# Hybrid encoder step: the two sequences of new tokens as one part of 32 rows, their caches by casting transfers

### What does this kernel compute?

```python
def mlstm_chunk(carry, inp):                     # L = 64 for prompts, one chunk of L = 16 for new tokens
    C, n, m = carry
    ...
    s = jnp.einsum("bthd,bshd->btsh", q, k) * w_intra          # causal within the chunk
    num = jnp.einsum("btsh,bshd->bthd", s, v) + w_state[..., None] * jnp.einsum("bthk,bhkv->bthv", q, C)
    den = jnp.sum(s, axis=2) + w_state * jnp.einsum("bthk,bhk->bth", q, n)
    h = num / jnp.maximum(jnp.abs(den), jnp.exp(-m_t))[..., None]
    C_new = decay[..., None, None] * C + jnp.einsum("bsh,bshk,bshv->bhkv", w_end, k, v)
    n_new = decay[..., None] * n + jnp.einsum("bsh,bshk->bhk", w_end, k)

def band_attention_cached(q, k, v, k_past, v_past, rel_bias):  # 512 cached rows + 16 new ones
    kb = jnp.concatenate([k_past, k], axis=1); vb = jnp.concatenate([v_past, v], axis=1)
    return attend(q, kb, vb, dist, None, rel_bias)

def merge_out(x, h_m, mz, h_a, az, gm, ga, w_bm, w_ba, w_out):
    mix = sigmoid(gm) * ((h_m * silu(mz)) @ w_bm) + sigmoid(ga) * ((h_a * silu(az)) @ w_ba)
    return x + mix @ w_out
```

### What does the change do?

S becomes one part of 32 rows: `T.subs` has one entry, `T.groups` (the two streams) still two. The scans, the attention and the state update still go by stream. A constant `newm` [32 x 34] holds a causal mask that is zero between the streams, and two columns that pick one stream's rows. The one mLSTM chunk of S sums, per head, two products with the values and two with the states, whose queries are copied into zeroed buffers, so that each state meets its own stream's queries. The states have buffers of their own, loaded at the start with n as a 129th column by a transfer, and stored in the same way.

```diff
-            self.subs = [dict(b=bb, t0=0, n=TS, c0=TS * bb) for bb in range(2)]
+            self.subs = [dict(n=2 * TS, c0=0)]
 def m_steps(T):
+    if T.kind == "s":
+        return [[("m_dec", T, 0), ("m_pre", T, 0)], [("m_mask", T, 0), ("m_cd", T, 0)], [], [("m_num", T, 0)], [("m_den", T, 0)],
+                [("m_rho", T, 0)], [("m_hm", T, 0)], [("s_upd", T, 0), ("m_fin", T, 0)], [("s_upd", T, 1)]]
 def cache_steps(T, j):
-    return [[("cache", T, j, tk)] for tk in range(4)]
+    return [[("cache", T, j, tk)] for tk in range(2)]
     # dense_steps
-        outs = new_out_steps(tiles[0], 0) + outs[:3] + new_out_steps(tiles[0], 1) + outs[3:]
+        S = tiles[0]
+        outs = [[("out", S, 0)]] + outs[:4] + [[("out", S, 1)]] + [outs[4] + [("y_store", S)]] + outs[5:]
     # schedule
-            out += interleave([[]] * 8 + m_steps(S) + state_steps(F) + m_steps(F), rest, head)
+            out += interleave([[]] * 2 + state_steps(F) + m_steps(F) + m_steps(S), rest, head)
     # TensorE, m_num
+                        if T.kind == "s":
+                            for gi in range(2):
+                                pe.i.matmul(px[0:L, o0:o0 + 129], lhsT=v3(SW[0:L, :], 4)[:, h, 0:L], rhs=vuS[gi][0:L, h, :], start=(gi == 0), stop=False)
+                            for gi in range(2):
+                                i = pe.i.matmul(px[0:L, o0:o0 + 129], lhsT=qpad[gi][:, h, :], rhs=CdS[gi][:, h, :], start=False, stop=(gi == 1))
+                            continue
     # TensorE, cache: eight transposes from the loaded bfloat16 block, for two blocks of 128 rows
-                    pe.wait_ge(ck_cast, t, j, tk)
+                    pe.wait_ge(ck_in[j], t, j)
     # ScalarE: the cast of the cached values is gone
-                elif name == "cache":
-                    ...
-                    act.i.activation(out=Vc[j][:, tk, :], in_=cst[(4 * j + tk) % 3][:, 512:1024], func=AF.Copy).then_inc(*cv_done.up(t, j, tk))
     # VectorE, cache: the cast of the cached keys is gone; one copy out of the transposes per two blocks
-                    dve.i.tensor_copy(out=ckb[tk % 2], in_=cst[(4 * j + tk) % 3][:, 0:512]).then_inc(*ck_cast.up(t, j, tk))
     # GpSimd
+            for gi in range(2):
+                pool.i.dma_start(out=hist[gi][0:3, :], in_=st_conv[gi]).then_inc(*hist_in.up("all" if gi else 0))
             pool.i.dma_start(out=wg[:], in_=w_g).then_inc(*wg_in.up("all"))
             ...
+                if name == "cache" and not a[0] and not a[1]:
+                    pool.wait_ge(eb_done, 7)
+                    for j in range(2):
+                        pool.i.dma_start(out=v3(kst[j], 4), in_=ck[j].rearrange("(t p) c -> p t c", p=128)).then_inc(*ck_in[j].up(t, j))
+                    pool.wait_ge(xs_done, 1, 3)
+                    for j in range(2):
+                        pool.i.dma_start(out=Vc[j], in_=cv[j].rearrange("(t p) c -> p t c", p=128)).then_inc(*cv_in.up(t, j))
     # SyncE: the states at the start (n as single float32 elements), stored in the same form
+                elif name == "init" and T.kind == "s":
+                    for gi in range(2):
+                        sp.i.dma_start(out=CS[gi][:, :, 0:128], in_=st_C[gi].rearrange("h k v -> k h v")).then_inc(*C_in.up(t, gi, "C"))
+                        sp.i.dma_start(out=CS[gi][:, :, 128:129], in_=st_n[gi].rearrange("h (k o) -> k h o", o=1), allow_slow_non_contiguous=True).then_inc(*C_in.up(t, gi))
-                elif name == "m_dec" and T.kind == "s":
-                    ...
-                    sp.i.dma_start(out=Cfv[:, :, 0:128], in_=st_C[b].rearrange("h k v -> k h v")).then_inc(*C_in.up(t, j))
-                    sp.wait_free(rows_free[t, "n_in", j])
-                    sp.i.dma_start(out=rows[0:4, 0:128], in_=st_n[b]).then_inc(*rows_in.up(t, "n_in", j))
```

More of the change, by code:

```diff
@@ L115, in __init__ @@
         else:
[L116 to L117 removed]
+            self.subs = [dict(n=2 * TS, c0=0)]
+            self.groups = [dict(b=bb, c0=TS * bb, n=TS, zoff=19 * bb, L=TS, subs=[bb], gi=bb) for bb in range(2)]
             self.NT, self.first, self.last = 2 * TS, True, True
@@ L166, in x_scan @@
     for g in range(len(T.groups)):
-        out += [[("scan", T, g)], [("decay", T, g)], [], [("decd", T, g), ("carry", T, g)], [], [("cols", T, g)]]
-    return out
+        out += [[("scan", T, g)], [("decay", T, g)], [], [("decd", T, g), ("carry", T, g)], []]
+    return out + [[("cols", T)]]
 def x_steps(T):
@@ L427, in build_program @@
         R1, R3 = R13[0:4, :], R13[32:36, :]
-        R2rows = sb("R2rows", [36, 512], F32)
-        R2, rows = R2rows[0:4, :], R2rows[32:36, :]
+        R2rows = sb("R2rows", [128, 512], F32)
+        R2, rows = R2rows[0:4, :], [R2rows[32 * i:32 * i + 4, :] for i in (1, 2, 3)]
         scr_n = sb("scr_n", [128, 512], F32)
@@ L551, in build_program @@
         Gext_in = signal("Gext_in", 16)
-        rows_in = signal("rows_in", 16)
-        hist_in = [signal(f"hist_in{i}", 16) for i in range(4)]
+        hist_in = signal("hist_in", 16)
         C_in = signal("C_in", 16)
-        ck_in, cv_in = y_in[0:3], y_in[3:6]
+        ck_in = [signal(f"ck_in{i}", 16) for i in range(2)]
+        cv_in = signal("cv_in", 16)
         acc_full = signal("acc_full")
@@ L693, in cols_full_of, with state_of @@
         def cols_full_of(t):
-            return t, len(tiles[t].groups) - 1
+            return t,
+        def state_of(gi):
+            return (0, 0) if gi else (0, "first")
         def before_probs(T, r, k):
@@ L787, in tensor_program @@
                 if name == "init" and T.kind == "s":
[L788 to L794, removed]
+                    pe.wait_ge(setup_v, "identb")
+                    pe.wait_ge(hist_in, "all")
+                    take("T", head_done, t)
+                    for gi in range(2):
+                        for ch in range(8):
+                            at = 4 * (8 * gi + ch)
+                            i = pe.i.transpose(pT[:, at:at + 3], hist[gi][0:3, ch * 128:(ch + 1) * 128], identb[0:3, 0:3])
+                    i.then_inc(*head_full.up(t))
                 elif name == "x_tr":
@@ L925, in tensor_program @@
                     i.then_inc(*upd_full.up(t, j))
+                elif name == "s_upd":
+                    gi, = a
+                    pe.wait_ge(ktok_done, t, 0)
+                    for hb in range(2):
+                        take(f"X{hb}", C_add, *state_of(gi))
+                    for h in range(4):
+                        px, o0 = pX[h // 2], (h % 2) * 129
+                        i = pe.i.matmul(px[:, o0:o0 + 129], lhsT=ktok[0:32, h * 128:(h + 1) * 128], rhs=vuS[gi][0:32, h, :],
+                                        start=True, stop=True)
+                    i.then_inc(*upd_full.up(*state_of(gi)))
                 elif name == "m_fin":
@@ L933, in tensor_program @@
                     i.then_inc(*hmT_full.up(t, j))
-                    if T.last and (T.kind == "s" or j == T.nsub - 1):
-                        pe.wait_ge(C_add, t, j)
-                        pb = fill((t, "n_out", j), n_done, t, j)
-                        pe.i.matmul(pb[0:4, 0:128], lhsT=Cfv[:, :, 128], rhs=ident_f[:, :], start=True, stop=True).then_inc(
-                            *n_full.up(t, j, "out"))
                 elif name == "score" and T.kind == "p":
@@ L1048, in tensor_program, with of_groups, conv_in @@
                     i.then_inc(*acc_full.up(t, "out", u))
-        def conv_tap_of(T, ch, jt):
-            B = room(T)
-            return [(B.z[:, ch, g["zoff"] + jt:g["zoff"] + jt + g["n"]], slice(g["c0"], g["c0"] + g["n"])) for g in T.groups]
+        def of_groups(T, x):
+            return v3(x[:, 0:32], 2) if T.kind == "s" else x[:, 0:512]
+        def conv_in(T, ch, jt):
+            z = room(T).z[:, ch, :]
+            return v3(z, 2)[:, :, jt:jt + 16] if T.kind == "s" else z[:, jt:jt + 512]
         def scalar_program(act):
@@ L1684, in gpsimd_program @@
                     L = T.subs[j]["n"]
-                    pool.wait_ge(gcols_done, t, len(T.groups) - 1)
+                    pool.wait_ge(gcols_done, t)
                     if T.kind == "s":
-                        pool.wait_ge(n_in, t, j)
-                    elif T.first and j == 0:
+                        pool.wait_ge(head_done, t)
+                        for gi in range(2):
+                            pool.i.memset(qpad[gi], 0.0).then_inc(*qpad_done.up("zero", gi))
+                        pool.wait_ge(C_in, t, 1)
+                        for gi in range(2):
+                            i = pool.i.tensor_tensor(out=CS[gi], in0=CS[gi], in1=bc(B.col[:, gi, 8:12], [128, 4, 129], 2), op=ALU.mult)
+                        i.then_inc(*C_dec.up(t, j))
+                        pool.wait_ge(v_done, t, "mv", 0)
+                        pool.wait_ge(upd_full, *before_m[t, j])
+                        for gi in range(2):
```

(17 more changed lines are left out.)

375 lines of the change are left out of this document (174 added, 201 removed).

### What did one profiled run look like?

One profiled execution on the slowest core, in us unless ns is written; L12 is line 12 of the kernel. 1 busy time (PEld: TensorE's weight loads), 2 busy tenths in 40 slices (PEclk: granted clock), 3 DMA queues, 4 the chain that ended last, 5 costly groups with the idle time before them and its releaser, 6 DMA issues.

```text
span 1731.8 us, 26841 instructions; the slowest of 8 cores (1708.3 to 1731.8 us)
## 1 busy us (share of the span) xinstructions
PE 1396.9 (81%) x7916; PEld 636.4 (37%) x7916; DVE 993.4 (57%) x1809; ACT 814.3 (47%) x1667; POOL 325.0 (19%) x420
## 2 busy tenths in 40 slices
PE   3575667776778988899868987898789889998787
PEld 3232333333333443344323443344334343343333
DVE  3843446923258655774458655865576556834552
ACT  3644525424236445644536444544565455534440
POOL 2111112222001241013202231123111410121011
PEclk9876777988879999899979998899989998999899
DMA  7665443854232354234522353235413451234414
GB/s 173 173 164 129 122 77 73 152 123 167 86 114 73 122 184 157 74 122 147 193 105 74 141 206 127 87 122 198 143 74 123 170 195 60 87 147 137 161 49 170
DMA packets 57140, 225.24 MB, mean 130 GB/s; under 512 B 7292, under 2 KB 11172, under 8 KB 38440
## 3 DMA queue, kind: packets, MB, share of 16 engines
q1 hardware_dynamic: 53256, 205.63, 34.2%
q0 software_dynamic: 3744, 17.90, 7.1%
HBM read 209.63 MB, written 40.17 MB: 144 GB/s over the span
## 4 chain that ended last, share of the span: by engine, by line
PE 51%; DVE 17%; issue 12%; ACT 10%; DMA 5%; POOL 3%; DVEq 1%; SPq 0%; ACTq 0%; POOLq 0%
PE ps_pB L830 7%; PE ps_pA L830 5%; PE ps_pB L1020 4%; PE ps_pA L1020 4%; PE ps_pTG L1047 3%; PE ps_pTG L1020 3%; DVE sb_cacc L1387 3%; PE ps_pX L967 3%; PE ps_pA L848 2%; PE ps_pB L848 2%; PE ps_pTG L830 2%; PE ps_pB L1047 1%; DVE sb_qkT L1394 1%; ACT sb_PT L1218 1%; DVE sb_scr_a L1562 1%
## 5 line engine op out<-in xcount | busy, mean ns | idle before, releaser
L830 PE MATMUL ps_pB<-sb_hT,sb_wbuf 128*128 128x512 bf16 x824 | 213.0, 405 | 8.8 <-DVE sb_vaug L1418 3.6
L830 PE MATMUL ps_pA<-sb_hT,sb_wbuf 128*128 128x512 bf16 x712 | 176.5, 393 | 12.1 <-DVE sb_scr_mz L1432 3.4
L1387 DVE SCALAR_TENSOR_TENSOR sb_cacc<-sb_zbuf,sb_cw,sb_cacc 128x512 f32<-128x512 bf16 x192 | 142.9, 744 | 22.9 <-ACT sb_zbuf L1133 9.5
L1218 ACT ACTIVATE sb_PT<-ps_pSS 128x1024 bf16<-128x1024 f32 (+1 forms) x112 | 81.0, 723 | 132.9 <-PE ps_pSS L947 120.9
L1720 POOL TENSOR_TENSOR sb_mixT<-sb_stage 128x512 bf16<-128x512 f32 x64 | 86.1, 1346 | 206.0 <-DVE sb_stage L1586 192.7
L830 PEld LDWEIGHTS ps_pB<-sb_hT,sb_wbuf 128*128 128x128 bf16 x824 | 78.8, 102 | 112.0 <-issue 38.8
L1712 POOL TENSOR_TENSOR sb_haT<-sb_scr_n,sb_scr_a 128x512 bf16<-128x512 f32 x32 | 46.5, 1453 | 374.7 <-DVE sb_scr_a L1562 374.7
L1562 DVE RECIPROCAL sb_scr_a<-sb_scr_a 128x256 f32<-128x256 f32 (+1 forms) x68 | 110.9, 1643 | 4.3 <-ACT sb_scr_a L1225 4.2
L1020 PE MATMUL ps_pB<-sb_hT,sb_wbuf 128*128 128x512 bf16 x456 | 109.4, 383 | 0.5 <-DVE sb_scr_mz L1432 0.5
L830 PEld LDWEIGHTS ps_pA<-sb_hT,sb_wbuf 128*128 128x128 bf16 x712 | 65.6, 100 | 98.1 <-issue 34.2
L1258 ACT ACTIVATE sb_thg<-ps_pB,sb_bfm_h 128x512 bf16<-128x512 f32 x57 | 39.2, 687 | 99.5 <-PE ps_pB L1020 77.3
(11 more groups left out here) (385 smaller groups left out, 2782.3 us busy)
## 6 DMA issues: line engine op xcount, KB each, us to landing
sb_wbuf<-wscr SPq DMA_DIRECT2D x127, 1024.0 KB, 5.7
sb_xin<-x_p SPq DMA_DIRECT2D x30, 512.0 KB, 6.8
sb_ybuf<-x_p SPq DMA_DIRECT2D x50, 256.0 KB, 7.8
y_p<-sb_ybuf SPq DMA_DIRECT2D x50, 256.0 KB, 3.8
sb_wbuf<-w_all POOLq DMA_DIRECT2D x9, 1024.0 KB, 10.5
wscr<-sb_wbuf SPq DMA_DIRECT2D x9, 1024.0 KB, 7.8
wscr<-w_all POOLq DMA_DIRECT2D x16, 512.0 KB, 13.3
sb_stage<-x_p SPq DMA_DIRECT2D x14, 256.0 KB, 3.0
```

The lines of the kernel that those rows point to most:

```text
L830: i = pe.i.matmul(pb[:, 0:NT], lhsT=wv8[ws][:, kc, c4 * 128:(c4 + 1) * 128], rhs=B.h[:, kc, 0:NT], start=(kc == 0), stop=(kc == 7))
L1218: act.i.activation(out=probs(k), in_=v3(PAIR[score_pair[t, r, k]][:], 2)[:, :, 0:128 * key_tile(T, k)[3]], func=AF.Exp, scale=0.125).then_inc(
L1387: i = dve.i.scalar_tensor_tensor(out=acc[:, c], in0=z, scalar=cw[:, 4 * ch + jt:4 * ch + jt + 1], in1=acc[:, c], op0=ALU.mult, op1=ALU.add)
```

### What were the times without the change?

| | |
|---|---|
| time, median of 3 runs (lowest to highest) | 1727.07 us (1725.2 to 1729.18) |
| the profiled execution: its own time, and the span of its slowest core | 1733.38 us, 1731.8 us |
| spans of the eight cores | 1708.3 to 1731.8 us |
| PE / DVE / ACT / POOL busy, share of the span | 81% / 57% / 47% / 19% |
| chain that ended last, by engine | PE 51%, DVE 17%, issue 12%, ACT 10%, DMA 5% |
| instructions, all engines | 26841 |
| DMA | 225.24 MB, mean 130 GB/s, 57140 packets |

### What happened to the run time?

Run time went down by 1.1%.

The changed kernel takes 0.9889 times the time of the kernel before, 95% interval [0.9847, 0.9931]: about 1709 us against 1728 us. (The plain median of its four runs, 1730.3 us, holds two in which one die had a clearly lower granted clock than the other; the ratio leaves them out, so two are left and its interval is wide.) The profiled execution took 1710.17 us.

What follows compares the result with a forecast made beforehand. It took TensorE to be held by chains through several engines in the first 350 us. Gains summed to 39 us, a third was taken off, 26 us stayed: 1701 us, range 1680 to 1727 us.

Steps and rivals of the forecast that it cites:

- the turning of n: In the first 350 us: turning n on its way in and out no longer holds TensorE, counted as 4.2 and 4.9 us.
- What bounds the kernel where the change acts: First 350 us: no engine is full; TensorE, taking steps in order, is held up by chains through several engines.
- The term of the chunks: First 350 us: one of six chunk updates goes; they wait 19.3 us in five waits, so 3.9 us gained.
- The cache term: Cached keys, first 350 us: casts ahead of transposes and buffer returns hold TensorE 23.2 us; 14 us counted as gained.
- The term of the token-row products: Small part's values and output projection: 16 matmuls fewer in each, at 379 ns, together 12.1 us gained.
- a third off: Over the summed gains: waits hide behind each other, freed time meets the next wait, so 26 us of 39 stay.
- as before: Rest of the kernel, outside the first 350 us: claimed to stay as it was.
- The first 43 us change little: Start of the kernel: claimed that its first 43 us change little.
- The strongest way to a slower kernel: Four cache transfers behind weight casts on GpSimd's queue, 53 us in a row; if 40 us came through, 1741 us.

### Why was the prediction right in direction and size, and wrong in its terms?

**What the time came from.** The kernel got faster, 0.9889 [0.9847, 0.9931], about 19 us, where 26 us were forecast. The main cause is the order of the mLSTM chunks in the first full tile's stretch: the chunk of the small part, one instead of two, stands behind the four of the full tile. With that order alone put back (the chunk first, behind eight empty steps instead of two), all else changed, the kernel takes 0.9951 [0.9937, 0.9965] of the time before, so 11 of the 19 us are gone, give or take 8, and the scores of the first full tile come 17 us later (268 us against 251; 278 before). TensorE's waits at the state updates go with it: on one core 19.3 us before, 4.4 us for the full tile's in the changed kernel, 14.9 and 6.4 us with the order put back.

The other 10 us by which those scores come sooner are not idle time: with the order put back TensorE is idle for 123.4 us up to there (median of the eight cores), against 117.5 us before, 6 us more, about what the later start costs. Its busy time is 144.2 us against 159.9, with 66 matmuls fewer. No run divides this between the one chunk fewer, the turning of n and the rest.

**"What bounds the kernel where the change acts" was right.** TensorE, taking its steps in order, was held by chains through several engines in the first 350 us. But the chain that counted was misread, and 21 of the 27 us gained up to the scores of the first full tile are busy time, of which the forecast counted only the products with tokens as rows (6 us by there).

**The term of the chunks counted their number and left out their order.** The forecast took the 19.3 us of waits at five state updates, divided them by five and counted 3.9 us for the chunk that is gone. The waits are not shared out evenly by the chunks: with five chunks in the old order they are 14.9 and 6.4 us, none less than with six. It depends on where the chunks stand: with the small one last, those of the full tile wait 4.4 us in all. That the granted clock rises with it, 0.81 against 0.78 to 0.79 up to the scores, was not in the sum at all; some 5 of the 17 us between the two orders are busy time by the median of the eight cores.

**The turning of n,** 4.2 and 4.9 us of waits counted in full, is gone from TensorE, and so are both waits. No run puts it back alone, so its worth stays open.

**The cache term was too large.** 14 us were counted of the 23.2 us that TensorE waited at the key transposes. With the float32 blocks and the casts put back, the scores of the first full tile come 4 us later and the ratio goes from 0.9889 to 0.9906; TensorE's idle time up to there is no longer than in the changed kernel (110.1 against 111.8 us). The step that failed is the one from "the casts are gone" to "the wait is gone". In the kernel before, TensorE did not wait for the first block: its transposes ran at 96 us, and the 23.2 us are waits at six later blocks, behind VectorE's casts; only two of these casts had themselves waited for the block to land (5.4 and 3.9 us). In the changed kernel the first transposes run at 109 to 111 us, behind a single wait of 11.0 to 12.6 us for a whole 512 KB, and the two casting transfers of the keys took a median 14.5 us to land, where a block of 256 KB took 3.6 to 4.4 us. The Trainium skill, page "DMA: Bandwidth & Descriptors", section "Issuing engines are not separate DMA queues", says that transfers started by SyncE, ScalarE and GpSimd end up on the same 16 DMA engines and interleave. The runs agree as far as they go: the move to GpSimd's queue took the casts away and the first block came no sooner, but some 13 us later. No run here shows the sharing by itself.

**The term of the token-row products was right in its work and wrong in its worth.** 32 matmuls of 379 ns, 12.1 us, are gone. Issued twice in the changed kernel, they cost 1 to 4 us, in a stretch where TensorE waits anyway (up to the first full tile's scores 16 of them raised its busy time by 2.1 us and left its idle time as it was, 111.2 against 111.8 us). The prediction itself had said that freed time meets the next wait, and took a third off for it; here that was not enough.

**The rest of the kernel is not "as before".** From the second full tile on, the lead falls from 39 us to 24 at the end, or 28 when the end is averaged over all executions. The new list in the schedule holds an empty step for every tile without the small part; one step more shifts how the chains are interleaved, and TensorE waits 20.9 us for the copy of h at the start of the next chunk instead of 9.6 (one core). Put into the kernel before, with nothing else changed, this step costs 0.44% [0.27, 0.62], 7.6 us, and lengthens TensorE's idle time between the scores of tiles 2 and 7 by 8 us; taken out of the changed kernel, it shortens that idle time by 7 us, and the kernel takes 0.9825 [0.9789, 0.9862] of the time before, an interval that overlaps that of the changed kernel. The full diff held the line, and it was not followed into the tiles where its list is empty.

**"The first 43 us change little" was wrong too.** Loads of the carried states ahead of the constants kept SyncE's queue for 13.64 and 9.62 us, and the full tile's projections began 5 us later by the median of the eight cores (45.3 us against 40.2). With the loads moved behind the constants they began at 40.9 us, and 3 to 4 us of that reached the later landmarks (ratio 0.9828 [0.9798, 0.9858], which overlaps that of the changed kernel).

**The strongest way to a slower kernel,** 40 us lost behind GpSimd's queue, did not happen: the wait at the transposes was 12.6 us at most, less than what it replaced. The weight casts did land later, a median 17.1 us against 13.3; the waits of TensorE for weights between 43 and 346 us, one of 5.3 and one of 3.3 us on the page's core, are small beside the 40 us.

**The sum came out close because errors met, which is luck.** Cache and products were given 26 us and brought 4 to 9; the order of the chunks, not named in the forecast, brought 11 by the ratios and 17 at the next milestone; and some 11 to 14 us were lost in the start and in the later tiles. Between the scores of tiles 1 and 2 the changed kernel gains another 12 us (219 us against 231). With the cache, the products or the loads of the states put back or moved, this stretch still takes 219 to 221 us, and 214 with the chunk ahead, so none of these makes more than 2 us of it. On one core VectorE waited 14.6 us for a residual block to land before, and 6.5 us after, and TensorE 11.8 and 4.3 us behind it. No run isolated this part, so its cause stays open: fewer and earlier transfers for the small part's outputs are the likely one, only argued.

### What carries over to other kernels?

In a program of in-order engines, ask first which chain comes ahead of which: five short dependent chunks cost 17 us more at the next milestone with the small one ahead than with it last. A wait in the profile is worth neither its length nor its share by count: 7.5 us less at one place left the engine's idle time as it was, so compare idle and busy time up to a milestone too. Work removed where the engine waits anyway can be worth a fraction of its busy time (12.1 us of matmuls: 1 to 4 us), so double a suspected cost to find its worth. Do not size a loss from one execution: the same empty step cost 20 us by two profiles and 7.6 us by the ratio. When a schedule is made by mixing chains in proportion, compare the order of steps in the parts that the change is not about: one empty step cost 0.44%.

### What did the runs show of the hardware that was not expected?

An issue on SyncE's queue normally took 0.3 to 0.6 us here. In the first 30 us of the changed kernel and of its variant with the states last, with weights, x and constants or states under way, single issues took 6.52 to 14.42 us, two of them on each core of the changed kernel. Which one was held moved with the order: a load of states of 256 KB and one of 2 KB (13.64 and 9.62 us), or, with those last, a constant of 4 KB (6.52 us) and one of 512 KB (9.96 us), while the same loads of states then took 0.5 to 1.2 us to issue. In the kernel before, no issue in the first 40 us took over 2.2 us on any core. Between 0 and 45 us the trace of core 5 shows these transfers:

```profile
DMA packets 3187, 7.53 MB, mean 167 GB/s; under 512 B 1348, under 2 KB 1988, under 8 KB 2672
```

```profile
DMA packets 5362, 8.04 MB, mean 179 GB/s; under 512 B 2506, under 2 KB 4170, under 8 KB 4848
```

The first is the kernel before, the second the changed one: 0.51 MB more, but 2175 more packets, 1158 of them under 512 B; the n vectors, moved by single float32 elements, would be 1024 of these (an estimate: two streams of four heads of 128). The Trainium skill, page "DMA: Bandwidth & Descriptors", section "Specifications", puts the least size for full rate at 512 B; no run here times the small packets alone. With the states last the first 45 us hold as many of them (2506 under 512 B), and the full tile's projections begin at 40.9 us, against 40.2 before and 45.3 in the changed kernel. So it was the place of these transfers ahead of the constants that delayed the start, and hardly their number.
